# Mixer: value rows folded in the projection's stage, the delta rule's first turn begun in the convolution's stage, powers turned by TensorE

### What does this kernel compute?

```python
def _gated_delta_rule(q, k, v, beta, g):
    """S_t = exp(g_t) S_{t-1} (I - beta_t k_t k_t^T) + beta_t k_t v_t^T ; o_t = S_t^T q_t"""
    ...
    g = jnp.cumsum(g.reshape(b, h, n, c), axis=-1)
    diff = g[..., :, None] - g[..., None, :]
    decay = jnp.where(incl, jnp.exp(jnp.where(incl, diff, 0.0)), 0.0)
    kb = k * beta[..., None]
    a_mat = jnp.where(strict, jnp.einsum("bhnid,bhnjd->bhnij", kb, k) * decay, 0.0)
    a_mat = a_mat + jnp.eye(c, dtype=q.dtype)
    rhs = jnp.concatenate([v * beta[..., None], kb * jnp.exp(g)[..., None]], axis=-1)
    sol = lax.linalg.triangular_solve(a_mat, rhs, left_side=True, lower=True, unit_diagonal=True)
    u, w = sol[..., :dv], sol[..., dv:]
    attn = jnp.einsum("bhnid,bhnjd->bhnij", q, k) * decay

    def step(state, inp):
        q_i, k_i, u_i, w_i, attn_i, gl_i = inp
        v_new = u_i - jnp.einsum("bhcd,bhde->bhce", w_i, state)
        o_i = (jnp.einsum("bhcd,bhde->bhce", q_i, state)
               + jnp.einsum("bhcs,bhse->bhce", attn_i, v_new))
        state = (state * jnp.exp(gl_i)[..., None, None]
                 + jnp.einsum("bhcd,bhce->bhde", k_i, v_new))
        return state, o_i
    state0 = jnp.zeros((b, h, dk, dv), q.dtype)
    ...

def _hyena_group(u, ...):
    """y = x2 * (h2 * (x1 * (h1 * v + d1 v)) + d2 (...))"""
    u = _dwconv(u, conv_w) + conv_b
    v, x1, x2 = [t.astype(f32) for t in jnp.split(u, 3, axis=-1)]
    kspec = _hyena_filter_spectrum(l, w1, b1, w2, b2, w3, b3, freq, wout)
    zz = v
    for o, gate in enumerate((x1, x2)):
        zz = gate * (_fft_conv(zz, kspec[:, o]) + skip[o] * zz)
    return _rmsnorm(zz, norm_w)
```

### What was edited?

The folding of the value rows (two VectorE operations), their turning on TensorE and their moves on ScalarE go from the start of `hyena` into `mixer_in`. In `hyena` the first backward product comes ahead of the last spectrum, which gets banks of its own. The decays and the key products of the delta rule's turn 0 are made in `hyena`, and in turn 0 the query products and the key and value rows have banks of their own; the products with the state, which is zero, are left out in turn 0. In every turn the transposes of x2, x4, z and z2 are no longer products: TensorE turns the power that ScalarE has moved, and ScalarE moves the turned one (`both_ways`). `piece_bank` gives the banks; `delta_places` lays out the tiles of the delta rule so that `hyena` can write them.

```diff
...
@@ -1697,6 +1700,14 @@
             pair(5)
             network(2)
             pair(6)
+            pe.wait_ge(S.sem("sums_out"), 1)
+            pe.wait_ge(S.sem("reduced"), 3)
+            for n in range(4):
+                pe.wait_ge(S.sem("folded_value"), n // 2 + 1)
+                for c in range(HYT):
+                    last = nc.tensor.transpose(m.bank[4 + n][:, c * P:(c + 1) * P],
+                                               folded[:, n // 2, c, n % 2 * P:(n % 2 + 1) * P], m.ident[:, :])
+                last.then_inc(S.sem("value_turned"), 1)
 
         @S.block.scalar
         def _(act):
@@ -1757,6 +1768,10 @@
                 if j and turn < 6:
                     act.wait_ge(S.sem(f"w_used{slot}"), turn + 1)
                     ring.split_act(act, nc, S, slot, turn + 1)
+            act.wait_ge(S.sem("folded_value"), 2)
+            for n in range(4):
+                act.wait_ge(S.sem("value_turned"), n + 1)
+                nc.scalar.activation(fold[:, n // 2, n % 2, :], m.bank[4 + n][:, :], ACT.Copy)
 
         @S.block.vector
         def _(dve):
@@ -1828,6 +1843,11 @@
                     values.dve_last(steps)
                 if n:
                     taps(n - 1)
+                if n == 20:
+                    dve.wait_ge(S.sem("qkv_out"), 12)
+                    for i, op in enumerate((ALU.add, ALU.subtract)):
+                        nc.vector.tensor_tensor(folded[:, i, :, :], hy_t[:, 0:HYT, 0:half],
+                                                hy_t[:, 0:HYT, half:T][:, :, ::-1], op).then_inc(S.sem("folded_value"), 1)
                 if n == 13:
                     values.dve_first(steps)
...
+def first_turn(nc, m, gates, made, qkv_t):
+
+
+    lanes = [Group(), Group()]
+    for l, b in enumerate(lanes):
+        b.gaps, b.down, b.across, b.grow = (made[name, l] for name in ("gaps_far", "down", "across", "q_decayed_even"))
+        b.ahead, b.chunk = m.bank[6 + l], (0, TT - 1)[l]
+    v = Group()
+
+    def heads(bank):
...
+        for l, b in enumerate(lanes):
+            nc.vector.tensor_tensor(b.gaps[:, :, :], for_heads(m.masks[:, l, 0, :]), over_heads(columns(gates.g, l), P),
+                                    ALU.mult).then_inc(S.sem("mask_g"), 1)
+
+    def pe_spread(pe, S):
+        for l, b in enumerate(lanes):
+            pe.wait_ge(S.sem("mask_g"), l + 1)
+            nc.tensor.matmul(b.ahead[:, :], m.ones[:, :], b.gaps[:, :, :], start=True, stop=True)\
+                .then_inc(S.sem("sum_spread"), 1)
+
+    def dve_gaps(dve, S):
+        for l, b in enumerate(lanes):
+            dve.wait_ge(S.sem("sum_spread"), l + 1)
+            nc.vector.tensor_tensor(b.gaps[:, :, :], heads(b.ahead), over_heads(columns(gates.sum, l), P), ALU.subtract)\
+                .then_inc(S.sem("gaps"), 1)
+        for l, b in enumerate(lanes):
+            dve.wait_ge(S.sem("gaps"), l + 1)
+            nc.vector.tensor_tensor(b.across[:, :, :], b.gaps[:, :, :], for_heads(m.masks[:, l, 3, :]), ALU.min)
+            nc.vector.tensor_scalar(b.down[:, :, :], b.gaps[:, :, :], 0.0, None, ALU.max).then_inc(S.sem("gap_signs"), 1)
+
+    def act_grown(act, S):
+
+        for l, b in enumerate(lanes):
+            act.wait_ge(S.sem("gap_signs"), l + 1)
+            nc.scalar.activation(b.across[:, :, :], b.across[:, :, :], ACT.Exp)
+            nc.scalar.activation(b.down[:, :, :], b.down[:, :, :], ACT.Exp, scale=-1.0)
+
+    def pe_keys(pe, S):
+        for l, b in enumerate(lanes):
+            pe.wait_ge(S.sem("gaps"), l + 1)
+            for h in range(HEADS):
+                k = qkv_t[:, HEADS + h, b.chunk * P:(b.chunk + 1) * P]
+                nc.tensor.matmul(b.ahead[:, h * P:(h + 1) * P], k, k, start=True, stop=True)
+
+    v.dve_steps, v.dve_gaps, v.pe_spread, v.pe_keys, v.act_grown = dve_steps, dve_gaps, pe_spread, pe_keys, act_grown
+    return v
+
+
+def hyena(nc, m, io, L, hy_t, fold, hid, turn0):
 
...
@@ -2067,21 +2162,16 @@
                                                     prod[o][:, i, f, :], start=(f == 0), stop=(f == TT - 1))
                         last.then_inc(S.sem(f"convolved{part}"), 1)
 
-            for n in range(4):
-                pe.wait_ge(S.sem("folded_value"), n // 2 + 1)
-                turned(n)
-            for n in range(4, 12):
+            for n in range(TT, 3 * TT):
                 if n == 6:
                     pe.wait_ge(S.sem("turned_back"), 1)
-                if n >= 8:
-                    pe.wait_ge(S.sem("rows_out"), n - 7)
                 turned(n)
             pe.wait_ge(S.sem("w_ready"), 1)
-            pe.wait_ge(S.sem("rows_out"), 8)
+            pe.wait_ge(S.sem("rows_out"), 4)
             for n in range(2 * TT):
                 taps(n)
             pe.wait_ge(S.sem("dft0"), 16)
-            pe.wait_ge(S.sem("rows_out"), 12)
+            pe.wait_ge(S.sem("rows_out"), 8)
...
@@ -2096,49 +2186,53 @@
             spectrum(1, 1)
             forward(0, 3)
             spectrum(1, 2)
+            pe.wait_ge(S.sem("dft2"), 16)
+            pe.wait_ge(S.sem("spectrum_out"), 7)
+            backward(0)
             spectrum(1, 3)
-            pe.wait_ge(S.sem("dft2"), 16)
-            pe.wait_ge(S.sem("spectrum_out"), 8)
-            backward(0)
             pe.wait_ge(S.sem("folded"), 2)
             for f in range(TT):
+                if f == 1:
+                    pe.wait_ge(S.sem("spectrum_out"), 8)
                 forward(1, f)
-            backward(1)
+            backward(1, 0)
+            turn0.pe_spread(pe, S)
+            backward(1, 1)
+            turn0.pe_keys(pe, S)
 
         @S.block.scalar
...
+                if o:
+                    odd_moved(7)
                 for t in range(2):
                     act.wait_ge(S.sem("convolved1"), 2 * o + t + 1)
                     if o:
                         act.wait_ge(S.sem("unfolded"), t + 1)
                     nc.scalar.activation(odd_part[:, t, :], m.bank[2 * t + 1][:, :], ACT.Copy)\
                         .then_inc(S.sem("odd_part"), 1)
+            turn0.act_grown(act, S)
...
         def _(dve):
             steps = Steps(dve, S.sem("dve_steps"))
-            for i, op in enumerate((ALU.add, ALU.subtract)):
-                nc.vector.tensor_tensor(folded_t[:, i, :, :], hy_t[:, 0:HYT, 0:half],
-                                        hy_t[:, 0:HYT, half:T][:, :, ::-1], op).then_inc(S.sem("folded_value"), 1)
 
...
@@ -2210,16 +2304,19 @@
             spectrum(1, 1)
             multiply(0, 3)
             spectrum(1, 2)
+            gated(0)
             spectrum(1, 3)
-            gated(0)
             dve.wait_ge(S.sem("spectrum_out"), 8)
             for f in range(TT):
                 multiply(1, f)
-            gated(1)
+            turn0.dve_steps(dve, S)
+            gated(1, 0)
+            turn0.dve_gaps(dve, S)
+            gated(1, 1)
     return z
 
 
-def delta_rule(nc, m, L, z_t, qkv_t, hy_rows, gates, then):
+def delta_rule(nc, m, L, z_t, qkv_t, hy_rows, gates, made, then):
 
...
@@ -2274,6 +2362,14 @@
         def sem(what, l):
             return S.sem(f"{what}{l}")
 
+        def piece_bank(b, which, n):
+
+            return b.ahead if n or which is None else b.bank[which]
+
+        def power(which, n):
+
+            return 4 * n + ("x2", "x4", "z", "z2").index(which) + 1
+
 
 
 
...
@@ -2351,28 +2448,30 @@
 
             def query_products(n):
                 for l, b in enumerate(lanes):
-                    wait("kk_beta", l, n)
-                    product(b.ahead, part(1, l, n), part(0, l, n), sem("kq", l))
+                    if n:
+                        wait("kk_beta", l, n)
+                    product(piece_bank(b, 0, n), part(1, l, n), part(0, l, n), sem("kq", l))
 
             def key_rows(n):
 
                 for l, b in enumerate(lanes):
                     if n < LAST:
-                        wait("attn", l, n)
-                        turn(b.ahead, part(1, l, n), sem("k_rows", l))
-
...
@@ -2383,8 +2482,15 @@
             def squares(n):
                 for l, b in enumerate(lanes):
                     wait("y_moved", l, n)
-                    product(b.bank[0], b.near, b.x)
-                    product(b.bank[1], b.x, b.near, sem("x2_done", l))
+                    if n == 0:
+                        wait("attn", l, n)
+                    product(b.bank[0], b.near, b.x, sem("power_made", l))
+
+            def squares_turned(n, l):
+                if n == 0:
+                    wait("k_end", l, n)
+                pe.wait_ge(sem("power", l), power("x2", n))
+                turn(lanes[l].bank[1], lanes[l].x2, sem("power_turned", l))
 
             def mean_squares(n):
                 for l in range(DIRS):
@@ -2407,8 +2513,14 @@
                                                m.ident[:, :])
                 last.then_inc(S.sem("hy_turned"), 1)
 
-            for piece in (spread, key_products, query_products, key_rows, value_rows, near_turned, far_turned, squares):
```

(138 more changed lines are left out.)

80 lines of the change are left out of this document (44 added, 36 removed).

### What does the profiler show before the change?

How to read it: one execution, slowest core, us unless ns; L and a number is a source line. 1 busy time by engine, 2 the same in 40 slices (tenths; PEclk the granted TensorE clock), 3 DMA queues, 4 the chain that set the end, 5 groups by cost and what they waited for, 6 DMA issues and landing times. The chain is left out here.

```text
span 4028.0 us, 46407 instructions
## 1 busy us (share of the span) xinstructions
PE 3878.1 (96%) x18280; PEld 3127.4 (78%) x18280; DVE 2204.5 (55%) x2868; ACT 1438.0 (36%) x1855; POOL 27.3 (1%) x27
## 2 busy tenths in 40 slices
PE   8999998999999999999899999999989999989998
PEld 6888863997888888785498888875877887877886
DVE  4335756655334434575565534576737763447763
ACT  4322421443332332342133333256334542334531
POOL 0000000000000000000000000020000000000000
PEclk9999999999999999999999999999999999999999
DMA  3223220002223222321001222310322222322222
GB/s 130 94 89 106 84 74 0 1 22 105 94 88 100 97 101 83 102 94 53 0 1 42 95 101 84 104 55 15 115 84 94 94 92 85 117 73 94 94 89 78
DMA packets 53043, 314.67 MB, mean 78 GB/s; under 512 B 6574, under 2 KB 7408, under 8 KB 24884
## 3 DMA queue, kind: packets, MB, share of 16 engines
q1 hardware_dynamic: 52916, 312.94, 22.6%
HBM read 308.65 MB, written 2.10 MB: 77 GB/s over the span
## 5 line engine op out<-in xcount | busy, mean ns | idle before, releaser
L145 PE MATMUL bank<-hidden_hi,w_hi 128*128 128x512 f32 x2688 | 1051.5, 391 | 23.6 <-DVE w_lo L181 12.7
L147 PE MATMUL bank<-hidden_hi,w_lo 128*128 128x512 f32 x2688 | 1047.6, 390 | 0.0
L146 PE MATMUL bank<-hidden_lo,w_hi 128*128 128x512 f32 x2688 | 1047.5, 390 | 0.0
L274 DVE TENSOR_TENSOR w_lo<-w_raw,w_hi 128x2048 fp32r<-128x2048 f32 (+1 forms) x276 | 568.4, 2059 | 384.7 <-ACT w_hi L269 379.6
L269 ACT ACTIVATE w_hi<-w_raw 128x2048 fp32r<-128x2048 f32 (+1 forms) x274 | 471.9, 1722 | 563.9 <-PE bank L147 530.3
L145 PEld LDWEIGHTS bank<-hidden_hi,w_hi 128*128 128x128 f32 x2688 | 505.5, 188 | 141.9 <-DVEq L261 14.9
L146 PEld LDWEIGHTS bank<-hidden_lo,w_hi 128*128 128x128 f32 x2688 | 505.7, 188 | 105.2 <-issue 0.2
L147 PEld LDWEIGHTS bank<-hidden_hi,w_lo 128*128 128x128 f32 x2688 | 505.5, 188 | 105.4
L145 PE MATMUL bank<-ffn_act_hi,w_hi 128*128 128x512 f32 x704 | 273.9, 389 | 0.0
L146 PE MATMUL bank<-ffn_act_lo,w_hi 128*128 128x512 f32 x704 | 273.9, 389 | 0.0
L147 PE MATMUL bank<-ffn_act_hi,w_lo 128*128 128x512 f32 x704 | 273.9, 389 | 0.0
(11 more groups left out here) (439 smaller groups left out, 5524.8 us busy)
## 6 DMA issues: line engine op xcount, KB each, us to landing
w_raw<-in_w_gu SPq DMA_DIRECT2D x132, 1024.0 KB, 4.8
w_raw<-in_w_down SPq DMA_DIRECT2D x96, 704.0 KB, 4.1
w_raw<-in_w_in SPq DMA_DIRECT2D x28, 1024.0 KB, 4.8
w_raw<-in_w_xattn SPq DMA_DIRECT2D x24, 1024.0 KB, 4.8
w_raw<-in_w_out SPq DMA_DIRECT2D x8, 1024.0 KB, 5.8
w_raw<-in_w_xattn_o SPq DMA_DIRECT2D x8, 1024.0 KB, 4.9
hyena_dft<-in_c_dft SPq DMA_DIRECT2D x6, 1024.0 KB, 9.9
w_raw<-in_w_qkv SPq DMA_DIRECT2D x6, 1024.0 KB, 4.8
```

What stands on the lines that cost most here:

```text
L145: nc.tensor.matmul(out, w_hi, x_hi, start=start, stop=False)
L146: nc.tensor.matmul(out, w_hi, x_lo, start=False, stop=False)
L147: return nc.tensor.matmul(out, w_lo, x_hi, start=False, stop=stop)
L274: nc.vector.tensor_tensor(self.lo[:, slot, 0:width], self.raw[:, slot, 0:width], self.hi[:, slot, 0:width].bitcast(F32), ALU.subtract)\
```

### What were the times without the change?

| | |
|---|---|
| time, median of 3 runs | 4028.63 us (4027.91 to 4029.07) |
| the profiled execution | 4029.81 us |
| its span, first to last instruction | 4028.0 us |
| mean granted TensorE clock | 0.981 |
| TensorE (PE) busy | 3878.1 us, 96% |
| VectorE (DVE) busy | 2204.5 us, 55% |
| ScalarE (ACT) busy | 1438.0 us, 36% |
| GpSimd (POOL) busy | 27.3 us, 1% |

### What was expected?

TensorE was taken to bound the delta rule's loop. Gains of 15, 13, 5.5 and 1 us, less 1 us lost, make 33.5 us a layer, 67 for two: 3963 us, range 3946 to 3988.

### What happened to the run time?

Change in run time: -1.3%.

The changed kernel takes 3974.01 us (median of 4 runs, 3971.79 to 3978.16) against 4028.85 us before: a ratio of 0.9865 (0.9852 to 0.9878), 54.8 us less. The profiled execution has a span of 3973.8 us at a mean granted clock of 0.984.

A forecast was written before the change was run, and what follows sets the result against it.

The forecast's parts named there:

- early folding: Start of the convolution: turning value rows earlier gives little, as filter weights arrive by DMA only at 568.86; 1 us won a layer.
- The loop: Delta rule's turns: 30 replaced products at 0.45 us, 13.5 us, plus four dropped state products, 3.6 us; 15 of 17 kept.
- The way to the loop: Ahead of the delta rule's loop: first x4 product 14.8 us sooner, less 1.7 us for the moved spread; 13 us kept.
- The spectrum in the wait: Convolution, ahead of the second forward round: last spectrum's 3.4 us fill 4.14 us idle and the clock holds; 5.5 us together.
- Folding in the projection: Projection: VectorE's 4.08 us of folding come in a dense place and may hold back a weight split; 1 us lost.
- The warning: Loop: two moves and turning in series set every turn, about 1.7 us, giving all back; 4040 us; slower: chance 0.02.
- delayed weight splits: Projection: weight splits held back by the folding, counted with the serial powers in the slower case of 4040 us.

### Why was the prediction right, and where a step of it was wrong?

The kernel went from 4028.85 to 3974.01 us, 54.8 us less; 3963 us had been forecast, with a range up to 3988. The direction and the main terms held; the step on the early folding had the wrong sign.

The main cause is work taken off TensorE where TensorE sets the pace: from the first x4 product on, the two mixers won 28.9 of their 59.0 us. With the transposes of the four powers x2, x4, z and z2 made by products again, and nothing else changed, the kernel took 3998.3 us, 24.3 more than the changed one; turn 1 went from 44.05 to 47.72 us, where the kernel before has 47.61. Turning four heads takes half of a product's time (0.45 against 0.89 us), and eight such pieces stand in a turn. The second cause is the shorter way to the loop, 15.2 and 15.0 us.

- **The loop, 15 of 17 us a layer.** The count was 13.5 us for 30 turnings in place of products and 3.6 us for four products with the zero state; 2 us were taken off because some turnings would wait for ScalarE's move. A layer won 14.6 us (14.3 in the second): 0.9 to turn 0's spread, 7.4 in turn 0, 3.6 in turn 1, 2.7 (2.5) from there to the output projection. Turn 1 gave 3.56 us, which is 8 x 0.445: no wait took any of it. In turn 0 the state products that are left out give about as much again. The waiting that was forecast is all in the last turn. Its six turnings should have given 2.7 us and gave nothing: from its x4 product to the output projection it took 45.42 us, where it had taken 45.45 at the same granted clock, mostly because TensorE waits 1.99 us for ScalarE, which makes squares and loads a table before it moves x4. This is read from the traces; no run took the wait away. The profile before was also read with a slip that did no harm: stretches of 26 us were taken for whole turns, and a turn is 47.61 us. The pieces had been counted from the code, so the sum did not rest on it.
- **The way to the loop, 13 us a layer.** From the last gating of the convolution to the first x4 product 14.8 us less were forecast, and it was 15.2 us less (15.0 in the second layer); less 1.7 us for the spread that TensorE does between the last backward products, 13.5 us are left. That the product also came at 699.84 us of the trace, where 699.5 had been named, is chance: the stages ahead of it had moved by several us in both directions. The forecast gave two reasons, the decays and key products made early and rows that no longer share one bank. With turn 0's decays and key products made at the delta rule's start again, the kernel took 3983.8 us, 9.8 more; only 7.1 of the 15.2 us came back. The other 8.0 us come from the rows' own banks, a new order of VectorE's pieces and work left out, as a group: which of them gave how much was not run.
- **The spectrum in the wait, 5.5 us a layer.** The last of the filters' spectra was to go into TensorE's wait ahead of the second forward round. Measured were 3.1 us of work off the path and 2.2 us (1.7 in the second layer) of clock. With the last spectrum put back the kernel took 3984.4 us, 10.4 more than the changed one, and both parts came back: 39.12 in place of 36.04 us up to the first backward product, and a clock of 0.90 in place of 1.00 behind the wait.
- **The early folding, 1 us won: this step failed.** It was argued from the right row: the filter weights come by DMA, whatever TensorE has turned by then. The filter products did start 1.2 us sooner after the stage's start (2.1 in the second layer). But that they would take as long as before was assumed without a word. The turning of the value rows had stood between TensorE's long wait and these products, and had filled its wait for the weights. With it gone TensorE was idle for 4.13 us (1.84 in the second layer), and a part of the filter products ran at 1.2 GHz: the granted clock was 0.50 from 572.62 to 580.00 us of the trace, and two of them took 2.07 us in place of 1.12. From their start to the first spectrum it was 27.5 us in place of 22.5. In all the way to the first spectrum grew by 3.7 us in the first layer and 2.9 in the second. With 36 turnings of the identity put into that wait, whose results nobody reads, it shrank by 3.7 and 5.4 us, and the kernel took 3967.2 us, 6.8 less for more work. With the fold back in the convolution it took 3960.65 us. Over all traces the way was 33.4 to 35.5 us with the fold in the convolution and 36.7 to 40.3 with the fold early.
- **Folding in the projection, 1 us lost.** This is not shown. The first mixer's convolution starts 0.55 us later, but among five kernels that are the same up to there its start differs by 3.2 us.
- **What the sum missed.** Of the 11 us between forecast and time, about 8.6 are the early folding in two layers (forecast -1, measured +3.7 and +2.9). About 2 more were lost behind the second mixer, where the two kernels do not differ.

The warning was that the time could end slower, near 4040 us, if the two moves and the turning of each power in series set every turn (about 10 us of that figure, for delayed weight splits, rest on no row). In turns 0 and 1 this did not come true: TensorE has other pieces between a product and its turning (the other lane's product, the next turn's value rows), and turn 1 became shorter by all that was taken off TensorE. In the last turn it did, for x4: the wait of 1.99 us took most of what the six turnings there would have given.

TensorE fell to the lower of its two clock levels in waits and began the next products slowly: in the first layer the wait was 4.13 us and the products behind it took 2.07 us a pair. This agrees with the Trainium skill, page "TensorE: Matmul & The Clock Gate", section "HAM oscillation — how this bites in real kernels", which describes it for waits for DMA. The same page's section "Part 4: PE-mode transpose" says of transposes, with durations for bf16, that they don't count as TensorE's activity for the clock in the same way. Here the 36 fp32 turnings in the wait did keep the clock up, with products at 1.12 us a pair directly behind them, and the measurement decides.

### What carries over to other kernels?

Count in the code how many pieces of work leave the engine that sets the pace, and price them from start to start in the timeline: that gave turn 1's gain exactly (8 x 0.445 us for 3.56). Then look for turns in which another engine has work of its own ahead of what the engine waits for, as ScalarE in the last turn here, where the same count gave nothing. Before work is moved out of a place where an engine would otherwise wait for a DMA, ask what the engine does there afterwards: on TensorE, small work in such a wait can be worth more than its removal, because the products behind it run at the full clock. Price not only when the work behind such a wait starts but also at which clock it runs. And a stage's independent head (masks, decays, key products) can be put beside the tail of the stage ahead, where engines wait for each other: here that was worth 5.4 and 6.0 us a layer.

### What did the runs show of the hardware?

A turning of four 128 x 128 fp32 blocks is half of a product's time on TensorE (4 records against 8; 0.45 against 0.89 us). With 36 turnings of the identity (4.09 us) in the wait for the weights, the filter products behind them began at the upper of TensorE's two clock levels; with TensorE idle there for 4.13 us the same products ran at a granted clock of 0.50 for several us. The same code of the last turn took 44.20 us at a granted clock of 1.00 and 47.06 us at 0.93. And the unchanged rest of the program (1835 us behind the second mixer's first output product) differed by up to 5.4 us between profiled executions of these kernels (1832.7 to 1838.1 us), so a part of a few us is read from its own stage and not from the total.
